# Second token attention: the values of a pair of units issued at the end of the pair, directly ahead of the next pair's scores

### Which function is being tuned?

```python
s = jnp.einsum('bqghd,bkgd->bghqk', qg, k)      # scores
p = masked_softmax(s, mask)                     # causal
o = jnp.einsum('bghqk,bkgd->bqghd', p, v)       # values
...
o = gc[..., 0:1] * o_c + gc[..., 1:2] * o_s + gc[..., 2:3] * o_w
return o.reshape(B, Q_BLOCK, ATTN_WIDTH_2)
```

### What was edited?

In TensorE's loop the values of a pair move from the even step, behind the first unit's transposes and ahead of the second half of the fill, to the end of the odd step that follows, behind both units' transposes; the next instruction behind them is the next pair's scores. VectorE's copy of `pv2` to SBUF moves by one step, and the last values and the first products of the next projection are ordered anew. The arithmetic is the same.

```diff
-        for n in range(NS2 + 3):
+        for n in range(NS2 + 2):
             if 0 <= n - 2 < NS2:
                 for e in range(2):
                     name_aux(("pt2", n - 2, e), banks=4 + e)
-            if 0 <= n - 3 < NS2 and (n - 3) % 4 == 3:
-                name_aux(("pv2", (n - 3) // 4), banks=6)
+            if n >= 7 and n % 4 == 3:
+                name_aux(("pv2", (n - 7) // 4), banks=6)
+        name_aux(("pv2", NS2 // 4 - 1), banks=6)
...
-            for n in range(NS2 + 3):
+            for n in range(NS2 + 2):
...
                 if 0 <= n - 2 < NS2:
                     sub_turn(n - 2)
-                if n == NS2 + 1:
-                    s_product(0, "P2")
-                if 0 <= n - 3 < NS2 and n % 2 == 0:
-                    sub_values((n - 3) // 2)
+                if n >= 5 and n % 2:
+                    sub_values((n - 5) // 2)
+            s_product(0, "P2")
+            sub_values(NS2 // 2 - 1)
...
-            for n in range(NS2 + 5):
-                if n >= 8 and n % 4 == 0:
-                    sub_out((n - 8) // 4)
+            for n in range(NS2 + 6):
+                if n >= 9 and n % 4 == 1:
+                    sub_out((n - 9) // 4)
```

### What did one profiled run look like?

The page is one execution under the profiler, slowest core; times in us unless marked ns, Lnnn a source line. Parts: engine busy times, 40 slices in busy tenths (PEclk is TensorE's granted clock), DMA queues, the critical chain, the costliest instruction groups (busy, mean ns, idle before and its releaser), DMA issues.

```text
span 1325.4 us, 16804 instructions
## 1 busy us (share of the span) xinstructions
PE 1293.7 (98%) x6016; PEld 874.0 (66%) x6016; DVE 882.3 (67%) x2050; ACT 364.8 (28%) x900; POOL 270.7 (20%) x264
## 2 busy tenths in 40 slices
PE   4999999999999999999999999999999999999998
PEld 3444555544544544886455556888888888888887
DVE  5898999679331465465456676676767767777563
ACT  4222121225200102232456676111223332330000
POOL 1168568215003287700000000000000000000000
PEclk9999999999999999999999999999999999999999
DMA  9773425651312112312103002212324224224210
GB/s 320 201 142 120 143 40 154 201 177 35 125 33 83 64 64 64 127 33 95 65 1 64 1 2 55 73 64 66 110 64 127 65 65 126 64 93 146 84 52 32
DMA packets 91038, 120.63 MB, mean 91 GB/s; under 512 B 16488, under 2 KB 52654, under 8 KB 90956
## 3 DMA queue, kind: packets, MB, share of 16 engines
q1 hardware_dynamic: 86256, 110.81, 27.3%
q10 hardware_dynamic: 2956, 5.05, 1.2%
q0 software_dynamic: 1744, 3.70, 0.9%
HBM read 111.00 MB, written 6.84 MB: 89 GB/s over the span
## 4 chain that ended last, share of the span: by engine, by line
PE 93%; DVE 3%; DMA 1%; issue 1%; ACT 1%; SPq 0%; POOL 0%; DVEq 0%; ACTq 0%; POOLq 0%
PE bank L1510 18%; PE bank L875 12%; PE bank L1536 10%; PE bank L888 9%; PE bank L1438 7%; PE bank L1396 6%; PE bank L910 5%; PE bank L1166 4%; PE bank L1276 4%; PE bank L1348 3%; PE bank L1376 3%; PE bank L1211 2%; PE bank L939 2%; PE bank L1481 2%; PE bank L1046 1%
## 5 line engine op out<-in xcount | busy, mean ns | idle before, releaser
L1510 PE MATMUL bank<-arena 128*128 128x256 f32 x1120 | 241.9, 379 | 0.0
L1510 PEld LDWEIGHTS bank<-arena 128*128 128x128 f32 x1120 | 212.8, 190 | 28.9
L875 PE MATMUL bank<-arena 128*128 128x512 f32 (+1 forms) x384 | 157.0, 565 | 0.0
L1536 PE MATMUL bank<-arena 128*128 128x256 f32 x616 | 133.1, 379 | 0.0
L888 PE MATMUL bank<-arena 128*128 128x512 f32 x288 | 127.7, 596 | 0.0
L1536 PEld LDWEIGHTS bank<-arena 128*128 128x128 f32 x616 | 117.0, 190 | 15.9
L910 PEld LDWEIGHTS bank<-arena 128*128 128x128 f32 (+2 forms) x660 | 77.7, 143 | 73.3 <-issue 45.7
L875 PEld LDWEIGHTS bank<-arena 128*128 128x128 f32 x384 | 71.9, 190 | 77.8 <-issue 73.6
L910 PE MATMUL bank<-arena 128*128 128x128 f32 (+2 forms) x660 | 93.1, 278 | 20.5 <-ACT arena L1620 9.0
L2924 DVE CUSTOM_DVE_ANT_0 arena<-bank,arena 128x128 f32<-128x128 f32 (+3 forms) x128 | 57.6, 487 | 66.3 <-PE bank L1348 65.0
L1438 PE MATMUL bank<-arena 128*128 128x256 f32 x448 | 97.6, 379 | 0.0
(11 more groups left out here) (388 smaller groups left out, 1945.5 us busy)
## 6 DMA issues: line engine op xcount, KB each, us to landing
arena<-in_w_in SPq DMA_DIRECT2D x14, 2048.0 KB, 8.1
arena<-in_w_up SPq DMA_DIRECT2D x20, 1024.0 KB, 7.0
arena<-in_w_ada SPq DMA_DIRECT2D x16, 512.0 KB, 8.7
arena<-in_w_down SPq DMA_DIRECT2D x8, 1024.0 KB, 7.4
arena<-in_w_out SPq DMA_DIRECT2D x2, 2048.0 KB, 9.9
arena<-in_w_attn_br SPq DMA_DIRECT2D x8, 512.0 KB, 8.2
arena<-in_w_o SPq DMA_DIRECT2D x2, 2048.0 KB, 7.7
rb_dram<-rb_one_dram ACTq DMA_DIRECT2D x1, 2560.0 KB
```

The costliest lines, as they stand in the source:

```text
L875: mm = pe.matmul(ps[:, 0:n], act[:, k, 128 * t:128 * t + 128], w[:, k, 0:n], start=(k == 0), stop=(k == kt - 1))
L1510: mm = pe.matmul(ps, left[:, k, :], right[:, k, :], start=(first and k == 0), stop=(k == 3), skip_group_check=True)
L1536: mm = pe.matmul(down_acc(i, name), left, right, start=first and name in ("P1", "P7", "P2", "P4"), stop=last, skip_group_check=True)
```

### How long did it take before?

| | before |
|---|---|
| median of 3 runs | 1327.5 us (1327.26 to 1329.16) |
| the profiled execution's own time / span | 1327.23 / 1325.4 us |
| PE, VectorE, ScalarE busy over the span | 98%, 67%, 28% |
| TensorE's granted clock, in this stage as in the whole | 1.00 |
| PE busy in 620 to 660 us | 38.56 of 40 us |
| PE busy in 700 to 740 us | 39.84 of 40 us |
| PE busy in 780 to 820 us | 40.00 of 40 us |
| VectorE / ScalarE busy in 780 to 820 us | 30.57 / 29.56 of 40 us |

### What happened to the run time?

New time over old: 1.0058, so slower.

The kernel became slower: 1334.9 us (median of 4, 1333.83 to 1336.93) against 1327.38 us before (median of 4), a ratio of 1.0058 with a 95% interval of 1.0044 to 1.0072. The profiled executions, at a mean granted clock of 1.00 both, have spans of 1332.0 and 1325.4 us, 6.6 us apart; the medians are 7.5 us apart, and two of the four runs of the kernel after had a mean granted clock of 0.999 and 0.996 and took 1335.75 and 1336.93 us, where the two at 1.00 took 1333.83 and 1334.06.

A forecast was written before the change was run, and what follows sets the result against it. TensorE was taken to bound the attention stage; about 2.5 us gained over 31 pairs, less under 1 us of waits in the last eight, was given as net about 2.2 us, hence 1325.3 us, range 1322.3 to 1328.3 us.

The forecast's parts named there:

- the list of waits that the new order opens: TensorE, attention stage: the only new wait priced was in the last eight pairs, some 0.1 us each, under 1 us.
- the steps between kinds of blocks: TensorE, 31 pairs: one entry to and one exit from narrow tiles go; net gain 0.05 to 0.12 us each, about 2.5 us.
- the chain of scores, scaling, turn and copy: Last eight pairs: ScalarE frees the second bank at 809.96 us, TensorE wants it at about 809.9; some 0.1 us lost each.
- the entry: TensorE, each pair: going from 128*128 tiles into the 64-wide ones costs about 0.09 us; one such step goes.
- the new step from transposes to fill: TensorE, each pair: a step that comes in with the new order, costing perhaps 0.03 us.
- The exit: TensorE, each pair: leaving the narrow tiles costs some 0.17 us; one such step goes.
- the new step from values to scores: TensorE, each pair: a step that comes in and may cost as much as leaving the narrow tiles did.
- The second turn: Last eight pairs: it starts closer, at about 809.46 us on the old trace's clock; some 0.1 us lost each, under 1 us.
- the 1.96 of the forecast: Last eight pairs: 1.0 + 0.96 us added to 807.50 us to place the second turn's start at about 809.46 us.
- its slower case: Last eight pairs: stalls of 0.5 us each while values to scores costs a full exit and entry; about 1330.5 us; slower: 0.08.

### Why was the prediction wrong?

It forecast 1325.3 us, within 1322.3 to 1328.3; the change brought the kernel from 1327.38 to 1334.9 us.

The words used below: a unit is one block of 128 queries (i = 0 to 3, with 128(i+1) keys), a pair of heads and one branch, and two units make a pair. A turn is the transposes of one unit's probabilities, which ScalarE then copies out of PSUM. The fill is the matmuls of independent projections that stand between; a fill tile of 128x512 is added up from 4 or 8 of them in one PSUM bank.

**What failed: the list of waits that the new order opens.** The prediction held that the values, moved behind the second turn, cost TensorE nothing but the steps between kinds of blocks, and looked for new waits only in the chain of scores, scaling, turn and copy. It left out that the values had been standing between the last matmul of one fill tile and the first of the next. All fill tiles share one PSUM bank, and the first matmul of a tile waits until ScalarE (tanh) or VectorE (gated product) has emptied it. With the values moved away, seven more handovers met a bank that was still full for about a microsecond (an eighth, ahead of the first values, was there before too): the profile names eight waits of 0.7 to 1.2 us, 7.5 us in total, against three of 1.2 us in total in the old order. From start to start, the transposes ahead of these eight fills take 10.99 us in all, where unstalled ones take 2.19 us (0.22 us for two instructions, six times, and 0.435 us for four, twice): 8.80 us more, of which the wait that was there before has 0.89.

**The fill's bank, wanted before it is emptied, is the main cause of the slowdown, about 8.8 us of the stage, and it was shown by removing it alone.** In the changed kernel one fill matmul was moved from the fourteenth pair of units to the first, so that tiles end in the second half of a pair, and values and scores follow before the next tile starts; the order of scores, turns and values stayed. That kernel took 1326.46 us, 0.9982 times the kernel before measured with it (0.9969 to 0.9994), where the change alone had given 1.0058 (1.0044 to 1.0072). Blocks i = 0 and 1, where tiles had ended in the even step, became 8.82 us shorter, and the rest of the stage kept its length to 0.01 us. The same move in the kernel before gave 1.0005 (0.9992 to 1.0017), so where the tiles ended did not matter in the old order: there either the values or a turn and the scores stood in the handover.

Two sections of one page of the Trainium skill, "PSUM — Partial Sum Buffer", bear on this. "The four PSUM rules" says that one matmul's output fits at most one bank, 512 float32 columns; the fill's tiles are 512 columns wide, so two of them can't stand in one bank at once. The trace agrees: at one of the eight places the tanh reads the old tile from 659.31 to 659.91 us, and the next tile starts at 660.05. The section "Engine vs sequencer instructions" says that ScalarE's and VectorE's queues are strictly first in, first out; the trace agrees, as the tanh starts at 659.31, only behind the copy of turned probabilities that starts at 658.98, though the last matmul of its tile had ended by 658.77.

**The steps between kinds of blocks: right in direction, too small.** The prediction took 0.05 to 0.12 us a pair from having the values run straight into the scores, as TensorE then enters and leaves the narrow (64-wide) tiles once less. In block i = 2, which has no new wait, eight pairs became 1.56 us shorter (50.65 to 49.09), 0.195 us each. At the entry it reckoned with 0.09 us less 0.03 for the new step from transposes to fill; transposes into fill took 0.09 us less than transposes into values (0.71 against 0.80 us), with that step in it. The exit it held to be cancelled by the new step from values to scores. The values did take 1.45 us to the next start in both orders, but a fill of four instructions took 1.72 us behind transposes and 1.82 us behind values, so 0.10 us of the exit was gained. The Trainium skill, page "TensorEngine Tiling (Array Packing)", section "Key Properties", says that a change of tiling mode drains TensorE; the trace agrees, with about 0.1 us at each of the two boundaries that went.

**The second turn: found, but priced at a quarter.** The prediction expected 0.1 us a pair, under 1 us in all, from ScalarE freeing the transposes' banks too late in the last eight pairs, by comparing when the second bank is free and wanted. The first bank was the one that held: without the values between, the first turn takes 0.93 us and its fill 0.86 where nothing is in its way, 1.79 us and not the 1.96 of the forecast, so TensorE wanted it earlier. From the fill's start to that of the transposes it is 1.20 us against 0.86, and the transposes behind take 0.07 us more (1.04 us to the next start, against 0.97). Pairs of block i = 3 without the compressed branch's part went from 6.71 to 6.93 us, where the shorter steps alone would have given 6.51: 0.42 us a pair. With one fill matmul a pair moved from block i = 2 to i = 3, on top of the moved handover, this cost changed place: i = 2, rid of 6.88 us of fill, became only 3.44 us shorter, 0.43 us a pair, i = 3 became only 3.46 us longer, and the kernel stayed at 0.9985 of the kernel before. At the end, where the last two turns now follow each other at once, the second waits for the same copy: it starts 1.44 us behind the first.

**The account.** Of 6.19 us by which the stage grew, blocks i = 0 and 1 gave 5.02 (the 8.82 us that moving one fill matmul took off, less the 3.80 by which these blocks are then shorter than in the kernel before), block i = 2 gave -1.56, and block i = 3 with the end +2.73 (1.63 in the first seven pairs, 1.10 in the last one and the end). The difference of the spans is 6.6 us, with 0.4 us from ahead of the stage.

The prediction's own terms do not add up to its figures: 2.5 us less eight times 0.1 is 1.7 us and not 2.2, and eight stalls of 0.5 us on 1327.5 are 1331.5 us and not the 1330.5 of its slower case. The stalls of that slower case did come, at 0.42 us a pair, but they are not what made the kernel slower: with them in place and the handovers covered it is faster than before. Its stage is then 2.64 us shorter than before (203.69 against 206.33), near the 2.2 of the forecast, and that is luck: the steps were worth more than twice as much and the late turns cost four times as much.

### What carries over to other kernels?

A block of work on the engine that sets the pace may be hiding a buffer's handover of quite another stream: before it is moved, list for every single-buffered PSUM bank which instruction ends one use and which starts the next, and see what stands between them in the new order. Where the handover loses its cover, shift where the tiles end rather than the block; here one matmul moved forward by thirteen pairs was worth 0.76%. Compare a change block by block: a stage that is partly faster and partly slower holds at least two mechanisms, and each can then be priced alone.

### What did the runs show of the hardware?

Leaving out one entry into the narrow tiles and one exit from them gave about 0.1 us each: transposes took 0.80 us into 128*64 tiles and 0.71 us into 128*128 ones, and a fill of four instructions 1.82 us behind the narrow tiles and 1.72 us behind transposes. The exit showed in the block behind it and not in the narrow block, which took 1.45 us into 64*64 and into 128*128 tiles alike.

A wait on a PSUM bank cost more than the profile's idle time says. The eight named waits, 7.5 us, stand in gaps that are 8.80 us longer than unstalled ones, and the fill behind is some 0.08 us longer as well (six instructions behind transposes: 2.65 us to the next start after a wait, 2.58 without). Behind the late turn a named wait of 0.17 us went with 0.42 us a pair.
